# Gate and up products of a feed-forward block by Strassen's scheme, down products by token halves

**Profile.** The page is one execution under the profiler, slowest core; times in us unless marked ns, Lnnn a source line. Parts: engine busy times, 40 slices in busy tenths (PEclk is TensorE's granted clock), DMA queues, the critical chain, the costliest instruction groups (busy, mean ns, idle before and its releaser), DMA issues.

```text
span 1489.6 us, 23042 instructions
## 1 busy us (share of the span) xinstructions
PE 1433.0 (96%) x9191; PEld 1361.5 (91%) x9191; DVE 762.6 (51%) x1274; ACT 492.2 (33%) x989; POOL 458.3 (31%) x452
## 2 busy tenths in 40 slices
PE   6999999989999999999999999999999999999996
PEld 6999988657977787899999999999999999999996
DVE  5489933327877778422434352425343343435256
ACT  5222124337866678422221121111211121112124
POOL 1113301577988889344120101010110101010104
PEclk9999999999999999999999999999999999999998
DMA  8731114943111100233111211202020202112012
GB/s 204 186 77 43 46 32 128 303 114 81 44 29 29 48 11 16 59 86 86 57 33 33 57 53 34 78 12 75 15 75 18 68 25 61 40 50 62 24 50 117
DMA packets 165819, 99.05 MB, mean 66 GB/s; under 512 B 35650, under 2 KB 160537, under 8 KB 165633
## 3 DMA queue, kind: packets, MB, share of 16 engines
q1 hardware_dynamic: 163217, 88.71, 21.5%
q0 software_dynamic: 2496, 8.88, 2.3%
HBM read 78.33 MB, written 13.19 MB: 61 GB/s over the span
## 4 chain that ended last, share of the span: by engine, by line
PE 88%; DVE 5%; ACT 3%; issue 2%; DMA 1%; DVEq 0%; POOLq 0%; SPq 0%; POOL 0%; ACTq 0%
PE psA L1128 16%; PE psB L1128 16%; PE psC L1128 16%; PE psC L770 5%; PE psA L821 4%; PE psB L821 4%; PE psC L821 4%; PE psA L1158 2%; PE psB L1158 2%; PE psC L1158 2%; PE psD L1096 1%; PE psD L1097 1%; PE psD L770 1%; DVE ybuf L1762 1%; PE psB L1073 1%
## 5 line engine op out<-in xcount | busy, mean ns | idle before, releaser
L2317 POOL TENSOR_TENSOR hid<-hid,rstdB 128x352 f32<-128x352 f32 x66 | 74.8, 1165 | 629.1 <-ACT hid L1590 629.1
L1523 ACT CAST wH<-wraw 128x1024 fp32r<-128x1024 f32 (+1 forms) x132 | 86.9, 658 | 257.6 <-PE psC L1128 175.8
L1983 DVE TENSOR_TENSOR wL<-wraw,wH 128x1024 fp32r<-128x1024 f32 (+1 forms) x132 | 107.6, 815 | 37.3 <-ACT wH L1523 37.3
L2290 POOL TENSOR_SCALAR wide<-wide,small 128x128 f32<-128x128 f32 (+7 forms) x64 | 109.5, 1730 | 19.2 <-DVE small L1957 18.9
L1128 PE MATMUL psA<-gH,wH 128*128 128x352 f32 x352 | 113.7, 323 | 0.5 <-DVE wL L1983 0.5
L1128 PE MATMUL psB<-gH,wH 128*128 128x352 f32 x352 | 113.7, 323 | 0.0
L1128 PE MATMUL psC<-gH,wH 128*128 128x352 f32 x352 | 113.5, 322 | 0.0
L1128 PE MATMUL psA<-gH,wL 128*128 128x352 f32 x352 | 113.1, 321 | 0.0
L1128 PE MATMUL psA<-gL,wH 128*128 128x352 f32 x352 | 113.0, 321 | 0.0
L1128 PE MATMUL psB<-gH,wL 128*128 128x352 f32 x352 | 112.9, 321 | 0.0
L1128 PE MATMUL psC<-gL,wH 128*128 128x352 f32 x352 | 112.9, 321 | 0.0
(11 more groups left out here) (424 smaller groups left out, 4209.9 us busy)
## 6 DMA issues: line engine op xcount, KB each, us to landing
wraw<-in_w_gu SPq DMA_DIRECT2D x44, 512.0 KB
wraw<-in_w_down SPq DMA_DIRECT2D x80, 128.0 KB
zraw<-in_w_in SPq DMA_DIRECT2D x12, 512.0 KB
xa<-in_x_prompt SPq DMA_DIRECT2D x8, 512.0 KB, 8.7
pages<-in_cache_cmp_kv SPq DMA_DIRECT2D x32, 128.0 KB, 2.4
qS<-qH SPq DMA_DIRECT2D x32, 128.0 KB, 2.4
qS<-qL SPq DMA_DIRECT2D x32, 128.0 KB, 2.4
xs<-in_x_prompt SPq DMA_DIRECT2D x8, 512.0 KB, 3.7
```

The costliest lines, as they stand in the source:

```text
L1523: sc_.copy(wH[:, par, 0:nk, :], wraw[:, par, 0:nk, :]).then_inc(s["wH_done"], 1)
L1983: dve.tensor_tensor(wL[:, par, 0:nk, :], wraw[:, par, 0:nk, :], wH[:, par, 0:nk, :].bitcast(F32), ALU.subtract).then_inc(s["wL_done"], 1)
L2290: pool.tensor_scalar(p, p, precs[q % 4][:, r:r + 1], None, ALU.mult).then_inc(s["scaled"], 1)
L2317: pool.tensor_tensor(hid[:, n, :], hid[:, n, :], rstdB[:, c0:c0 + cw], ALU.mult).then_inc(s["up_scaled"], 1)
```

**Timings so far.**

| | before |
|---|---|
| median of 3 runs | 1489.44 us (1488.37 to 1490.79) |
| profiled execution | 1491.66 us, span 1489.6 us |
| PE (TensorE matmul) | 1433.0 us, 96% of the span, 9191 matmuls |
| PEld (weight load) | 1361.5 us, 91% |
| DVE (VectorE) | 762.6 us, 51% |
| ACT (ScalarE) | 492.2 us, 33% |
| POOL (GpSimd) | 458.3 us, 31% |
| share of the chain that ended last | PE 88%, DVE 5%, ACT 3%, issue 2%, DMA 1% |
| matmuls of line 1128 in the chain | psA 16%, psB 16%, psC 16% |

**Computes.**

```python
D_MODEL = 1024
D_FF = 2816
...
def residual_update(x, conv_o, pool_o, nsa_o, w_out, g2, w_gu, w_down):
    x = x + jnp.concatenate([conv_o, pool_o, nsa_o], axis=-1) @ w_out
    gu = rmsnorm(x, g2) @ w_gu
    return x + (jax.nn.silu(gu[..., :D_FF]) * gu[..., D_FF:]) @ w_down
```

**Change tried.** For each of the units 1 to 21 the gate and up columns together form a 2 x 2 block matrix: rows gate and up, columns the first and the second 512 input features. The tokens form another: input feature halves by token halves of 528. The product of the two is made with Strassen's scheme (in its form with 15 additions): seven products of 128 outputs x 512 features x 528 tokens, in place of eight. Each product is 4 feature blocks x 3 parts x 2 matmuls of 264 columns. The sums of token blocks (`tF`, split into `tH` and `tL`) are formed once, after the output projection, by VectorE and ScalarE. The sums of weight blocks (`sum_w`, four for each unit, of 128 x 512) are formed by VectorE in place in the raw weights before they are split. The sums of the products are formed on the way out of PSUM (`add`, seven for each unit). Unit 0 is computed in the old way. The down products of units 0 to 19 are made by token halves: 8 blocks x 2 halves x 2 units x 3 parts x 2 matmuls of 264 columns for each pair. Weights arrive in five buffers of 256 KB (`rawg`, `rawd`) and are rounded and split in pieces of 128 x 256 into a ring of four; a unit's product takes two pieces, a down block one. PSUM is used as four pairs of banks in turn. Each engine runs through one list of steps, and takes results out two steps behind. The final norm's gain has a buffer of its own (`gF`), loaded after the last gate and up product, and the last pair's `w_down` low part is made after the last results of the loop are added.

```diff
...
+TH, CH = TT // 2, TT // 4
+KH = KD // 2
+NPROD, NRING, NRAW, NASLOT = 7, 4, 5, 3
...
+def ffn_items():
+
+    items = []
+    for F in range(1, KF):
+        items.append(("u", F))
+        if F % 2 == 0 and F < KF - 2:
+            items.append(("d", F // 2 - 1))
+    return items + [("d", NF - 2)]
+
+
+def ffn_steps():
+
+    steps, half, job, part = [], 4, 0, 2 * KD + 3
+    used = {h: ("third_mm", 2 * KD + h + 1) for h in range(3)}
+    used[3] = ("unit_mm", WB + 2)
+    for kind, F in ffn_items():
+        for p in range(NPROD if kind == "u" else KD):
+            if kind == "u":
+                part += 1
+                used[half] = ("third_mm", part)
+                mine, jobs = (half, half + 1), (job,)
+            else:
+                mine, jobs = (half,), (job, job + 1)
+            half, job = half + len(mine), job + len(jobs)
+            used[mine[-1]] = ("unit_mm", WB + 2 + job)
+            steps.append((kind, F, p, mine, jobs))
+    return steps, used
...
+        names = ("A11", "A12", "A21", "A22", "X") if kind == "u" else range(4)
+        got = {}
+        for name in names:
+            slot, after = free.pop(0)
+            if name != "X":
+                loads[slot] += 16
+            got[name] = slot
+            places[kind, F, name] = (slot, after, loads[slot])
+        for name, p in ((("A11", 2), ("A21", 3), ("X", 4), ("A12", 5), ("A22", 6)) if kind == "u" else
+                        [(b, 2 * b + 1) for b in range(4)]):
+            free.append((got[name], last[p]))
...
+            def gu_step(F, p, halves, j):
+
+                at = 0 if p < 2 else TH
+                mH, mL = ((gH[:, 0:KH, 0:TH], gL[:, 0:KH, 0:TH]), (gH[:, KH:, 0:TH], gL[:, KH:, 0:TH]), (tH[1], tL[1]),
+                          (tH[2], tL[2]), (tH[0], tL[0]), (gH[:, KH:, TH:], gL[:, KH:, TH:]), (tH[3], tL[3]))[p]
+                if F == 1 and p in (2, 3, 4, 6):
+                    pe.wait_ge(s["t_form"], {2: 5, 3: 6, 4: 7, 6: 8}[p])
+                job_free(j)
+                b = pair[job_pair(j)]
+                for x, h in enumerate(halves):
+                    pe.wait_ge(s["wL_done"], rest_count(h))
+                    for k in range(2 * x, 2 * x + 2):
+                        for wt, mv in ((wHs, mH), (wHs, mL), (wLs, mH)):
+                            for c in range(2):
+                                mm = pe.matmul(b[:, c, :], wt[:, h % NRING, k % 2, :], mv[:, k, CH * c:CH * c + CH],
+                                               start=(k == 0 and wt is wHs and mv is mH), stop=(k == KH - 1 and wt is wLs))
+                    mm.then_inc(s["unit_mm" if x else "third_mm"], 1)
...
+            def dn_step(f, m, h, jobs):
+
+                if m == 0:
+                    pe.wait_ge(s["aL_done"], 3 + 2 * (2 * f + 1))
+                pe.wait_ge(s["wL_done"], rest_count(h))
+                for th, j in enumerate(jobs):
+                    job_free(j)
+                    b = pair[job_pair(j)]
+                    for k in range(FT):
+                        a = a_slot(FT * f + k)
+                        for wt, mv in ((wHs, aHs[a]), (wHs, aLs[a]), (wLs, aHs[a])):
+                            for c in range(2):
+                                at = TH * th + CH * c
+                                mm = pe.matmul(b[:, c, :], wt[:, h % NRING, k, :], mv[:, at:at + CH],
+                                               start=(k == 0 and wt is wHs and mv is aHs[a]), stop=(k == FT - 1 and wt is wLs))
+                    mm.then_inc(s["unit_mm"], 1)
...
+            def round_half(kind, F, p, x, h):
+
+                if kind == "d":
+                    if p % 2 == 0:
+                        slot, _, count = raw_of(kind, F, p)
+                        sc_.wait_ge(s[f"load_in{slot}"], count)
+                elif x == 0:
+                    if p in (0, 1, 6):
+                        slot, _, count = raw_of(kind, F, p)
+                        sc_.wait_ge(s[f"load_in{slot}"], count)
...
+                        sc_.wait_ge(s["w_sum"], 4 * (F - 1) + {2: 3, 3: 2, 4: 1, 5: 4}[p])
+                name, count = USED[h - NRING]
+                sc_.wait_ge(s[name], count)
+                sc_.copy(wHs[:, h % NRING, :, :], raw_half(kind, F, p, x)).then_inc(s["wH_done"], 1)
...
+                kind, F, p, _, jobs = FSTEPS[t]
+                if kind == "u" and p == 0:
+                    if F == 1:
+                        sc_.wait_ge(s["aL_done"], 3)
+                    else:
+                        sc_.wait_ge(s["hid_done"], 3 + 2 * (F - 2) + 1)
+                    sc_.wait_ge(s["unit_mm"], job_count(jobs[0]))
+                    sc_.copy(flat2(parts[:, 0, :]), pair[job_pair(jobs[0])]).then_inc(s["act_part"], 1)
+                elif kind == "u" and p in (2, 6):
+                    sc_.wait_ge(s["t_done"], 3 + 2 * (F - 1) + (1 if p == 2 else 2))
+                    q = parts[:, 1 if p == 2 else 0, :]
+                    sc_.activation(q, q, ACT.Silu).then_inc(s["act_part"], 1)
+                for back in (1, 2):
+                    if t >= back and FSTEPS[t - back][0] == "u" and FSTEPS[t - back][2] == NPROD - 1:
+                        round_a(FSTEPS[t - back][1], 2 - back)
+
+            for t, (kind, F, p, halves, jobs) in enumerate(FSTEPS):
...
+            lo, hi = slice(0, TH), slice(TH, TT)
+            dve.wait_ge(s["unit_mm"], WB)
+            dve.tensor_tensor(tF[0], yT[:, 0:KH, hi], yT[:, 0:KH, lo], ALU.subtract).then_inc(s["t_form"], 1)
+            for h in range(4):
+                dve.wait_ge(s["wH_done"], rest_count(h))
+                dve.tensor_tensor(wLs[:, h, :, :], wraw[:, 1, 2 * h:2 * h + 2, :], wHs[:, h, :, :].bitcast(F32), ALU.subtract
+                                  ).then_inc(s["wL_done"], 1)
+
+            def combine(out, cols, first, other):
+
+                for k in range(KH):
+                    if other is tF[0]:
+                        dve.wait_ge(s["t_gain"], k + 1)
+                    op = dve.scalar_tensor_tensor(out=out[:, k, :], in0=yT[:, first + k, cols],
+                                                  scalar=gain2[:, first + k:first + k + 1], in1=other[:, k, :],
+                                                  op0=ALU.mult, op1=ALU.subtract)
+                op.then_inc(s["t_form"], 1)
+
+            def rest_t(k, count):
+
+                dve.wait_ge(s["t_gain"], count)
+                dve.wait_ge(s["t_form"], 4)
+                dve.tensor_tensor(tL[k], tF[k], tH[k].bitcast(F32), ALU.subtract).then_inc(s["t_form"], 1)
+
+            combine(tF[1], hi, KH, tF[0])
+            dve.wait_ge(s["t_form"], 2)
+            combine(tF[2], lo, 0, tF[1])
...
+            def rest_half(kind, F, p, x, h):
+
+                dve.wait_ge(s["wH_done"], rest_count(h))
+                dve.tensor_tensor(wLs[:, h % NRING, :, :], raw_half(kind, F, p, x), wHs[:, h % NRING, :, :].bitcast(F32),
+                                  ALU.subtract).then_inc(s["wL_done"], 1)
+
+            def sum_w(out, a, b, op):
+
+                dve.tensor_tensor(out[:, :, :], a[:, :, :], b[:, :, :], op).then_inc(s["w_sum"], 1)
+
+            def weights(kind, F, p, halves):
+
+                if kind == "u":
+                    a11, a12, a21, a22, both = (rawg[RAWS[kind, F, n][0]] for n in ("A11", "A12", "A21", "A22", "X"))
+                    done = 4 * (F - 1)
+                if kind == "u" and p == 2:
+                    dve.wait_ge(s["w_sum"], done + 3)
+                    sum_w(a12, a12, a11, ALU.subtract)
+                for x, h in enumerate(halves):
+                    rest_half(kind, F, p, x, h)
+                if kind == "u" and p == 0:
+                    for n in ("A21", "A22"):
+                        slot, _, count = RAWS[kind, F, n]
+                        dve.wait_ge(s[f"load_in{slot}"], count)
+                    if RAWS[kind, F, "X"][1]:
+                        dve.wait_ge(s["wL_done"], RAWS[kind, F, "X"][1])
+                    sum_w(both, a21, a22, ALU.add)
+                    dve.wait_ge(s["w_sum"], done + 1)
+                    sum_w(a21, a21, a11, ALU.subtract)
+                elif kind == "u" and p == 1:
+                    dve.wait_ge(s["w_sum"], done + 2)
+                    sum_w(a11, both, a11, ALU.subtract)
...
+                        dve.wait_ge(s["y_add"], 2 * KD * (F - 1) + 2 * p + th + 2 if F else 1)
+                        y = flat2(yT[:, p, TH * th:TH * th + TH])
+                        dve.tensor_tensor(y, y, pair[job_pair(j)], ALU.add).then_inc(s["y_add"], 1)
...
+                    dve.wait_ge(s["unit_mm"], job_count(jobs[0]))
+                    if p == 1:
+                        dve.wait_ge(s["act_part"], 3 + 3 * (F - 1) + 1)
+                        dve.wait_ge(s["hid_done"], 3 + 2 * (F - 1))
+                        add(b, a)
+                        scale(b, 0, done + 1)
+                    elif p == 2:
+                        add(a, a)
+                    elif p == 3:
```

(235 more changed lines are left out.)

184 lines of the change are left out of this document (80 added, 104 removed).

**Estimate beforehand.** TensorE's matmuls were taken to bound the feed-forward part: 1489 us, less 38 us of matmuls, plus 4 us (2 at the start, 2 before the last stage), gives 1455 us, range 1446 to 1474.

**Effect.** The edit saved 2.4% of the run time.

The changed kernel takes 1454.05 us (median of 4 runs, 1452.03 to 1456.86); the kernel before took 1490.12 us beside it (4 runs). The ratio is 0.9758, with a 95% interval of 0.9735 to 0.9781: 36 us less. The profiled execution is the slowest of the four (1456.86 us) and has a span of 1455.0 us.

A forecast was written before the change was run, and what follows sets the result against it.

The forecast's parts named there:

- TensorE as the bound: Feed-forward stretches: TensorE busy the whole time at full clock, VectorE 39% of it, so the matmuls set the time.
- The cost of a shorter matmul: Feed-forward matmuls: 159 ns at 352 columns and 133 ns at 288 give about 123 ns at 264.
- the predicted 38: TensorE's feed-forward matmuls: 46 us saved over 21 gate and up units, 8 us given back in ten down groups.
- VectorE's load: Each Strassen unit: 19 us of VectorE work within 20.7 us of matmuls, a tight fit with few stalls.
- The start: Forming token sums, some 20 us of VectorE, mostly hides behind the first unit's 23 us of matmuls; 2 us allowed.
- The end: Before the last stage: the last low weights are made after the final additions, costing 2 us.

**Why the prediction was right in its direction and its sum, and which terms were off.**

**The main cause.** The kernel became 36 us faster because TensorE sets the pace of the feed-forward part and has 1/8 fewer columns to work off in the gate and up products of 21 of the 22 units. With the eighth product put back and all else kept, the kernel took 1514.1 us instead of 1454.1 us. The scheme itself is therefore worth 60 us, and the structure that carries it costs some 23 of them: 1514.1 against 1491.3 us for the kernel before, measured beside it. By an estimate from the costs of a matmul below, 14 us of the 23 are the shorter matmuls (5,952 at 121.9 ns against 4,464 at 159.3 ns); most of the rest are the stalls at both ends.

**TensorE as the bound.** The prediction read from the busy shares (TensorE 100% of the loop, VectorE 39%) that the matmuls set the time. This held: with the change TensorE is still busy for all of 440 us in the loop, 760 to 1200 us, and the eighth product put back cost its full 60 us.

**The cost of a shorter matmul.** The prediction drew a line through the costs at 352 and 288 columns (159 and 133 ns) to 123 ns at 264. Measured were 121.9 ns: 1 ns less, in 5,448 matmuls about 6 us. The unit's gate and up went from 144 x 159.3 ns = 22.9 us to 168 x 121.9 ns = 20.5 us, a gain of 2.5 us where 2.2 us was forecast, and the down products of a pair from 22.9 to 23.4 us, a loss of 0.5 us where 0.8 us was forecast. Together 52 - 5 = 47 us instead of the predicted 38. Only 6 of these 9 us come from the cost: the other 3 are rounding in the prediction's sum, since 159.3 and 123 ns give 41 us when the 2.2 and 0.8 us are not rounded before they are multiplied. From 264 to 352 columns a matmul grows by 37.4 ns, 0.42 ns a column, which is close to one column for each cycle of 2.4 GHz. At that rate 352 and 264 columns take 146.7 and 110.0 ns, and both measured costs are 12 to 13 ns above it. This fixed part is paid 984 times more often than before and is what the eighth fewer columns do not save. The Trainium skill, "TensorE: Matmul & The Clock Gate", Back-to-back issue gap, gives N/2.4 + 2.5 ns for an isolated single matmul of N columns at full clock. Here, with a weight load for each matmul and fp32r data, 12 ns stand above N/2.4, and the measurement decides.

**VectorE's load.** The prediction put VectorE at 19 us for a unit's 20.7 us and called that a tight fit with few stalls. In two units in a row (935.9 to 976.9 us) VectorE is busy for 31.1 of 41.1 us, 15.6 us a unit. The single operations were sized well: 0.45 us for a low part of a weight piece, 0.84 us for a weight sum and 0.70 us for one of 528 elements add up to 18.8 us a unit. But consecutive ones overlap by more than was allowed for. Over 300 us of the loop VectorE's share is 76%, and no wait of TensorE stands in the trace from 765 to 1400 us. With three of the four weight sums cut to 8 elements VectorE did 12 us less in 300 us, TensorE one matmul more (2463 against 2462), and the time was 1453.0 us, within the scatter of the changed kernel. The fit was looser than forecast.

**The start, the term that was mis-sized.** The prediction said that forming the token sums mostly hides behind the first unit and allowed 2 us. It left out the three reciprocals, 6.8 us of VectorE in a row in front of the first Strassen weights. TensorE then stood still for 3.4, 0.2 and 1.1 us, 4.7 us in all, and for a few microseconds behind the first of these it ran partly at 1.2 GHz: granted clock 0.62 and 30 matmuls in 5 us where 41 fit, another 1.3 us. With multiplications in the place of the reciprocals (1.4 us) the long stall vanished, 2.0 us in two short stalls remained, and the kernel took 1450.1 us, 4 us less. That also settles what the long stall waited for: VectorE's serial list, not ScalarE's rounding.

**The end.** The prediction allowed 2 us because the low parts of the last down weights come after the last additions. The gap is 1.98 us, as allowed. In the profiled execution the granted clock behind it also fell (0.86 from 1410 to 1420 us, 57 matmuls where 68 fit, 1.6 us more). The gap alone does not explain that: with the eighth product put back, with three of the four weight sums cut to 8 elements, and with multiplications in the place of the reciprocals, the same gap of 1.98 us stood there and the clock read 1.00 behind it. Why it fell in this one execution stays open. With the low parts made ahead of the last additions the gap was 0.86 us; the time of 1452.5 us lies 1.6 us lower, which is within the scatter of the runs. The price of the gap is thus read from the trace and not shown by the times.

**How the sum came out.** From the first feed-forward matmul to the first of the last stage it was 737.9 us before (707.2 to 1445.1) and is 700.4 us now (708.9 to 1409.3), 37.5 us less. By the costs of the matmuls it should be 47 us less. Of the missing 9.5 us, 8.7 are found at the two ends: 0.7 us in unit 0, where the up product waits for ScalarE, 4.7 us of stalls at the first Strassen products, 1.3 us or more of slow clock behind them, and 2.0 us at the end. The kernel before had waits of its own in this stretch, 0.5 and 0.8 us, so that some 2 us are not placed. The last stage is 1.2 us longer (45.7 against 44.5 us), with the slow clock at its beginning. The whole part begins 1.7 us later; in the executions with the new structure that start lies anywhere from 707.5 to 709.2 us, so no run tells how much of it is the change's. Together that is -47.0 + 9.5 + 1.2 + 1.7 = -34.6 us, the difference of the two profiled spans. The prediction had -38 + 4 = -34 us. That it stands 1 us from the measured time is partly luck, because two errors nearly cancel: the matmuls came out 9 us cheaper than forecast, and all the rest, with 4 us allowed, 8 us dearer.

**What to carry to other kernels.**

Where one engine is busy all the time, count its work in the unit that costs (here columns, at a price read from two widths in the trace), and test the count by putting the saved work back: it tells the saving apart from what the restructuring costs. Fewer columns in more and shorter matmuls give part of the saving back, here 12 ns for each of 984 extra matmuls. And list every operation that the helping engine has queued ahead of the first new operand: here three reciprocals, 6.8 us together, stood at the edge of the loop and held TensorE for 3.4 us. Such a stall can cost more than its length: in all four profiled executions with it the granted clock was lower behind it. After the gap of 1.98 us at the end of the loop this was so in one of four.

**What the runs showed that I had not expected.**

- A reciprocal on VectorE took 2.5 us for 128 x 384 (6.78 us for the three), and a multiplication of the same tile 0.56 us (1.40 us for the three).
- A low-part operation of 128 x 256 takes 0.42 us alone and up to 1.56 us beside GpSimd. In the changed kernel's trace (GpSimd, then VectorE):

```profile
1101.58 1.33 POOL L2636 TENSOR_TENSOR parts<-parts,rstdB 128x528 f32<-128x528 f32 x1 [11.91 <-DVE parts L2347]
1106.69 1.72 POOL L2636 TENSOR_TENSOR parts<-parts,rstdB 128x528 f32<-128x528 f32 x1 [3.78 <-DVE parts L2347]
```

```profile
1100.80 1.32 DVE L2347 TENSOR_TENSOR parts<-psA,parts 128x528 f32<-128x528 f32 x2
1102.03 1.16 DVE L2277 TENSOR_TENSOR wLs<-rawd,wHs 128x256 fp32r<-128x256 f32 x1
1103.12 0.69 DVE L2347 TENSOR_TENSOR parts<-psB,parts 128x528 f32<-128x528 f32 x1
...
1106.53 0.70 DVE L2319 TENSOR_TENSOR parts<-parts 128x528 f32<-128x528 f32 x1
1107.14 1.56 DVE L2277 TENSOR_TENSOR wLs<-rawd,wHs 128x256 fp32r<-128x256 f32 x1
```

  Both long ones started while GpSimd's multiplication ran and ended 0.3 us after it. The wait goes the other way too: GpSimd's multiplication took 1.72 us where it started just behind a VectorE operation with both inputs in SBUF (1106.53 us), and 1.33 us where it started during an addition out of PSUM (the second of the pair from 1100.80 us). The Trainium skill, "SBUF — State Buffer", Who interferes with whom, says that a VectorE operation with two SBUF inputs and a GpSimd operation that reads SBUF share a port pair that one of them holds for its whole length; these rows agree. In this kernel VectorE's slack absorbs it.
- What the clock adds to a stall differs from run to run. Behind the same stall of 3.4 us the granted clock from 740 to 745 us read 0.62 in the changed kernel, 0.59 with the eighth product put back, 0.84 with three weight sums cut and 1.00 with the last low weights made early (there 0.66 in the 5 us before). With the long stall removed it read 1.00 from 735 to 760 us, although two stalls of 0.8 and 1.1 us remained. Behind the gap of 1.98 us at the end of the loop it fell in the changed kernel (0.83 over the next 10 us, 53 matmuls) and read 1.00 with the eighth product put back, with the weight sums cut and with multiplications for reciprocals (63 matmuls each).
